# A two-layer decoder trunk: branch gates, branch outputs and their sum computed in feature blocks, with 19 unread identity matmuls at two places

## The edit

All gate columns and all branch outputs are computed in feature blocks. The first slab (C4) shrinks from 386 to 272 columns, eight further gate slabs of two or three blocks follow, and VectorE instead of ScalarE takes the gates out of PSUM; four sigmoids run on the stored gates. The weighted branch outputs are added with features on the partitions, so y goes to its high and low parts without transposes, in three pieces, and the output projection waits for the piece it reads. The 128 values of A are computed as a feature block and transposed by the new step `avT`; the 512 values of B move to two slabs of 256 columns in rows. GpSimd's folds are gone: the first norm adds eight blocks on TensorE, and in the other two VectorE folds once. The input x is loaded in three parts, the last one on the queue of the weights. `keep_busy` multiplies the identity with itself: 9 times ahead of the first weights, 6 and 4 times at the router, into banks that nobody reads. In layer 1 the step that turns x back into rows (`xrows`) moves ahead of slab C3, and the ring's place of a unit is counted from the last unit. The diff is cut to its core; empty lines and some context are left out.

```diff
@@ -43,36 +43,32 @@
 A0, B0, C0, G0 = 0, 768, 2304, 3856
 SW = 386
 SLABS = {
-    "C4": (3840, SW, [("g", 0, 1, "cg", 0), ("t", 0, 16, 370), ("t", 1, 16, 370)]),
+    "C4": (3840, GRANK + 2 * P, [("g", 0, 1, "cg", 0), ("f", 0, 2, "gates", 0)]),
     "C0": (C0, 384, [("f", 0, 2, "cq", 0), ("f", 2, 1, "ck", 0)]),
     "C1": (C0 + 384, 384, [("f", 0, 1, "ck", 1), ("t", 0, 128, 256), ("t", 1, 128, 256)]),
     "C2": (C0 + 768, 384, [("t", 0, 0, 384), ("t", 1, 0, 384)]),
     "C3": (C0 + 1152, 384, [("t", 0, 0, 384), ("t", 1, 0, 384)]),
     "A0": (A0, 384, [("f", 0, 2, "aq", 0), ("f", 2, 1, "aq", 2)]),
-    "A1": (A0 + 384, 384, [("f", 0, 1, "aq", 3), ("f", 1, 1, "ak", 0), ("t", 0, 256, 128), ("t", 1, 256, 128)]),
+    "A1": (A0 + 384, 384, [("f", 0, 1, "aq", 3), ("f", 1, 1, "ak", 0), ("f", 2, 1, "avf", 0)]),
     "B0": (B0, 384, [("f", 0, 2, "bq", 0), ("f", 2, 1, "bq", 2)]),
     "B1": (B0 + 384, 384, [("f", 0, 1, "bq", 3), ("f", 1, 2, "bk", 0)]),
-    "B2": (B0 + 768, 384, [("f", 0, 2, "bk", 2), ("t", 0, 256, 128), ("t", 1, 256, 128)]),
-    "B3": (B0 + 1152, 384, [("t", 0, 0, 384), ("t", 1, 0, 384)]),
+    "B2": (B0 + 768, 256, [("f", 0, 2, "bk", 2)]),
+    "B3": (B0 + 1024, 256, [("t", 0, 0, 256), ("t", 1, 0, 256)]),
+    "B4": (B0 + 1280, 256, [("t", 0, 0, 256), ("t", 1, 0, 256)]),
 }
-for _g in range(1, 8):
-    SLABS[f"G{_g}"] = (3840 + SW * _g, SW, [("t", 0, 0, SW), ("t", 1, 0, SW)])
-GATE0 = SW - GRANK
+GATE_BLOCKS = [(0, 2), (2, 3), (5, 3), (8, 3), (11, 3), (14, 3), (17, 3), (20, 2), (22, 2)]
+for _g, (_at, _n) in list(enumerate(GATE_BLOCKS))[1:]:
+    SLABS[f"G{_g}"] = (G0 + P * _at, P * _n, [("f", 2 * _b, min(2, _n - 2 * _b), "gates", _at + 2 * _b) for _b in range((_n + 1) // 2)])
 PIECES = {
-    "C4": [(0, GATE0, "gates", 0)],
     "C1": [(0, 256, "cv", 0)],
     "C2": [(0, 256, "cv", 256), (256, 128, "cr", 0)],
     "C3": [(0, 384, "cr", 128)],
-    "A1": [(0, 128, "av", 0)],
-    "B2": [(0, 128, "bv", 0)],
-    "B3": [(0, 384, "bv", 128)],
+    "B3": [(0, 256, "bv", 0)],
+    "B4": [(0, 256, "bv", 256)],
 }
-for _g in range(1, 8):
-    PIECES[f"G{_g}"] = [(0, SW, "gates", GATE0 + SW * (_g - 1))]
-
-WCOLS = [(0, 352), (352, 352), (704, 320)]
+
 OCOLS = [(0, 384), (384, 384), (768, 256)]
 FCOLS = [(384 * c, 384) for c in range(6)] + [(2304, 256), (2560, 256)]
 NF = len(FCOLS)
@@ -98,11 +94,11 @@
 def mixer_steps(l):
-    names = ["norm", "C4", "C0", "z", "C1", "bT", "C2", "C3"] + (["xrows"] if l else []) + ["kdT", "aT", "A0", "u", "A1", "oC", "swap",
-             "B0", "S0", "B1", "B2", "P0", "S1", "V0", "oCT", "B3", "G1", "P1", "S2", "V1", "G2", "G3",
-             "P2", "S3", "V2", "G4", "G5", "P3", "G6", "V3", "G7"]
+    names = ["norm", "C4", "C0", "z", "C1", "bT", "C2"] + (["xrows"] if l else []) + ["C3", "kdT", "aT", "A0", "u", "A1", "oC", "swap", "avT",
+             "B0", "S0", "B1", "B2", "B3", "P0", "S1", "V0", "oCT", "B4", "G1", "P1", "S2", "V1", "G2", "G3",
+             "P2", "S3", "V2", "G4", "G5", "P3", "G6", "V3", "G7", "G8"]
     out = [(n, 0) for n in names]
-    out += [("branch", n) for n in range(8)] + [("yT", 0), ("branch", 8), ("yT", 1)]
+    out += [("branch", n) for n in range(9)]
     return out + [("wo" if l else "wof", s) for s in range(3)]
@@ -169,8 +162,8 @@
-SQ_DONE = (2, 5, 6)
-SQ_BLOCKS = ((0,), (0,), (0, 4, 5, 6, 7))
+SQ_DONE = (2, 5, 7)
+SQ_BLOCKS = (tuple(range(KD)), (0, 1, 2, 6, 7), (0, 1, 4, 5, 6, 7))
@@ -456,7 +456,7 @@
-            return {"raw": raw, "hi": w_hi, "lo": w_lo}[part][:, n % RING, 0:size]
+            return {"raw": raw, "hi": w_hi, "lo": w_lo}[part][:, (n - UNITS0) % RING, 0:size]
@@ -562,6 +562,7 @@
+                    sp.dma_start(xf[:, 4:8, :], t["x"][:, 4:8, :]).then_inc(s_x[2], 16)
@@ -652,26 +653,6 @@
-            def fold(to, of, n):
-                return pool.tensor_tensor(xT[:, to:to + n, :], xT[:, to:to + n, :], xT[:, of:of + n, :], ALU.add)
-
-            for h in range(2):
-                pool.wait_ge(sq_done, h + 1)
-                link(fold(4 * h, 4 * h + 2, 2))
-                link(fold(4 * h, 4 * h + 1, 1))
-            fold(0, 4, 1).then_inc(sq_folded, 1)
-            pool.wait_ge(sq_done, SQ_DONE[0] + 2)
-            link(fold(0, 3, 3))
-            pool.wait_ge(sq_done, SQ_DONE[1])
-            link(fold(0, 6, 2))
-            link(fold(0, 1, 1))
-            fold(0, 2, 1).then_inc(sq_folded, 1)
-            for g in range(2):
-                proj_read(pool, FIRST[0, ("down", 0)][1] + g)
-            link(pool.tensor_tensor(xT[:, 0:4, :], xf[:, 0:4, :], xf[:, 0:4, :], ALU.mult))
-            link(fold(0, 2, 2))
-            fold(0, 1, 1).then_inc(sq_folded, 1)
-
@@ -766,8 +747,8 @@
-            act.dma_start(xf[:, 0:4, :], t["x"][:, 0:4, :]).then_inc(s_x[0], 16)
-            act.dma_start(xf[:, 4:8, :], t["x"][:, 4:8, :]).then_inc(s_x[1], 16)
+            for q in range(2):
+                act.dma_start(xf[:, 2 * q:2 * q + 2, :], t["x"][:, 2 * q:2 * q + 2, :]).then_inc(s_x[q], 16)
@@ -793,9 +774,10 @@
+                        act.wait_ge(s_x[1], 16)
-                        act.wait_ge(s_x[1], 16)
+                        act.wait_ge(s_x[2], 16)
@@ -809,6 +791,8 @@
+                        if h:
+                            input_squares(0, 4)
@@ -826,23 +810,34 @@
                         rows_square(2)
                         norm_root(3)
                     elif name in SLABS:
-                        if name == "G7":
-                            slab_read(act, l, "B2")
+                        if name in ("G6", "G7", "G8"):
+                            g = int(name[1]) - 1
+                            first = 0 if name == "G6" else GATE_BLOCKS[g][0]
+                            slab_read(act, l, f"G{g}")
+                            some = gates[:, first:sum(GATE_BLOCKS[g]), :]
+                            act.activation(some, some, ACT.Sigmoid).then_inc(gates_done, 1)
                         for b, bank in enumerate(SLABS[name][2]):
                             if bank[0] != "t":
                                 continue
                             projected(act, p + b)
                             tt = bank[1]
                             for c, w, dst, at in PIECES[name]:
-                                func = ACT.Silu if dst == "cr" else ACT.Sigmoid if name in ("G4", "G5", "G6", "G7") else ACT.Copy
+                                func = ACT.Silu if dst == "cr" else ACT.Copy
                                 ins = act.activation(buf[dst][:, tt, at:at + w], proj_bank(p + b)[:, c:c + w], func,
                                                      scale=nrm[:, 4, tt:tt + 1])
                             ins.then_inc(proj_free[(p + b) % BANKS], 1)
-                        if name == "G4":
-                            slab_read(act, l, "G3")
-                            for tt in range(TT):
-                                g = buf["gates"][:, tt, 0:GATE0 + 3 * SW]
-                                act.activation(g, g, ACT.Sigmoid)
+                    elif name == "avT":
+                        aux_filled(act, a)
+                        act.activation(buf["av"][:, :, :], aux_bank(a)[:, 0:T].rearrange("p (a b) -> p a b", a=TT), ACT.Copy
+                                       ).then_inc(aux_free[a % BANKS], 1)
+                    elif step == ("branch", 0):
+                        slab_read(act, l, "G8")
+                        some = gates[:, GATE_BLOCKS[8][0]:sum(GATE_BLOCKS[8]), :]
+                        act.activation(some, some, ACT.Sigmoid).then_inc(gates_done, 1)
+                    elif name == "branch" and i >= 6:
+                        k0, k1 = OCOLS[i - 6][0] // P, sum(OCOLS[i - 6]) // P
+                        act.wait_ge(y_ready, y_banks(l, i - 6))
+                        act.activation(hT_hi[:, k0:k1, :], xT[:, k0:k1, :], ACT.Copy).then_inc(y_hi_done, 1)
                     elif name == "z":
                         aux_filled(act, a)
@@ -882,12 +877,6 @@
-                    elif name == "yT":
-                        for g in range(2):
-                            aux_filled(act, a + g)
-                            k = 4 * i + 2 * g
-                            act.activation(hT_hi[:, k:k + 2, :], aux_bank(a + g).rearrange("p (a b) -> p a b", a=2),
-                                           ACT.Copy).then_inc(part_hi, 1)
@@ -1044,6 +1033,11 @@
+            def fold_squares(m, to, of, n):
+
+                dve.wait_ge(sq_done, SQ_DONE[m] - 1)
+                dve.tensor_tensor(xT[:, to:to + n, :], xT[:, to:to + n, :], xT[:, of:of + n, :], ALU.add).then_inc(sq_folded, 1)
+
@@ -1061,6 +1055,12 @@
+
+            def y_rest(l, s):
+
+                k0, k1 = OCOLS[s][0] // P, sum(OCOLS[s]) // P
+                dve.wait_ge(y_hi_done, 3 * l + s + 1)
+                dve.tensor_tensor(hT_lo[:, k0:k1, :], xT[:, k0:k1, :], hT_hi[:, k0:k1, :].bitcast(F32), ALU.subtract).then_inc(y_lo_done, 1)
@@ -1225,24 +1225,22 @@
```

(127 more changed lines are left out.)

## The program it belongs to

```python
def mixer_block(h, w_in, ...):
    (a_q, a_k, a_v, b_q, b_k, b_v, c_q, c_k, c_v, c_r, c_g, gates) = jnp.split(h @ w_in, split_idx, axis=-1)
    o_a = swa_sink_attention(a_q, a_k, a_v, sinks)     # 8 query heads, 2 key/value heads
    o_b = moba_attention(b_q, b_k, b_v)                # 8 heads
    ...                                                # o_c: gated linear attention
    g = jax.nn.sigmoid(gates).reshape(B, S, N_BRANCH, D_MODEL)
    y = g[:, :, 0] * (o_a @ w_branch_a) + g[:, :, 1] * (o_b @ w_branch_b) + g[:, :, 2] * (o_c @ w_branch_c)
    return y @ w_o

for l in range(DEPTH):
    x = x + mixer_block(rms_norm(x, norm1_g[l]), w_in[l], ...)
    h = rms_norm(x, norm2_g[l])
    x = x + (swiglu(h, ...) if l % 2 == 0 else moe_swiglu(h, ...))
return rms_norm(x, final_norm_g)
```

## The kernel as it stood

| what | value |
| --- | --- |
| time before, median of 3 runs | 1092.31 us (1089.91 to 1092.91) |
| time of the profiled execution | 1086.97 us |
| its span in the profile | 1085.2 us |
| TensorE busy | 1048.2 us, 97% |
| VectorE busy, ScalarE busy, GpSimd busy | 510.2, 410.1, 36.5 us |
| chain of waits: share of TensorE | 88% |
| start to start in the timeline: matmul of 352 columns in rows | 0.160 us |
| start to start in the timeline: matmul of 256 columns in feature blocks | 0.117 us |
| experts: from the first gather to the last expert matmul | 734 to 1074 us |

### One profiled run, no edit

The page is one execution under the profiler, slowest core; times in us unless marked ns, Lnnn a source line. Parts: engine busy times, 40 slices in busy tenths (PEclk is TensorE's granted clock), DMA queues, the critical chain, the costliest instruction groups (busy, mean ns, idle before and its releaser), DMA issues.

```text
span 1085.2 us, 20844 instructions
## 1 busy us (share of the span) xinstructions
PE 1048.2 (97%) x9115; PEld 862.5 (79%) x9115; DVE 510.2 (47%) x721; ACT 410.1 (38%) x642; POOL 36.5 (3%) x73
## 2 busy tenths in 40 slices
PE   3999999999999999999999999999999999999996
PEld 3999999999999999999999999895554563563552
DVE  5465765377666665475566554745111111111112
ACT  5563576534544344347455583351111011011012
POOL 6000000000200000010000000010000000000000
PEclk9999999999999999999999999998999999999999
DMA  6453445564656566645344447887999999999991
GB/s 226 136 159 116 146 124 157 149 191 150 200 178 187 154 205 203 191 150 174 117 127 138 146 144 250 304 335 248 391 401 398 402 403 398 401 405 398 400 366 41
DMA packets 126905, 255.31 MB, mean 235 GB/s; under 512 B 7361, under 2 KB 76001, under 8 KB 126818
## 3 DMA queue, kind: packets, MB, share of 16 engines
q1 hardware_dynamic: 125954, 251.89, 66.6%
q10 hardware_dynamic: 864, 2.11, 0.5%
HBM read 252.93 MB, written 1.05 MB: 234 GB/s over the span
## 4 chain that ended last, share of the span: by engine, by line
PE 88%; DMA 3%; DVE 3%; SPq 2%; ACT 2%; POOL 1%; issue 1%; DVEq 0%; ACTq 0%; POOLq 0%
PE ps L1577 32%; PE ps L1572 9%; PE ps L1574 9%; PE ps L1573 9%; PE ps L1566 9%; PE ps L1568 9%; PE ps L1567 9%; SPq L553 2%; DMA e_ring<-in_moe_w_down 1%; POOL xhat L656 1%; DMA raw<-in_w_o 1%; DMA raw<-in_w_in 1%; DVE w_lo L995 1%; ACT w_hi L709 1%; PE ps L1792 0%
## 5 line engine op out<-in xcount | busy, mean ns | idle before, releaser
L995 DVE TENSOR_TENSOR w_lo<-raw,w_hi 128x1536 fp32r<-128x1536 f32 (+3 forms) x149 | 250.0, 1700 | 148.2 <-ACT w_hi L709 148.1
L709 ACT ACTIVATE w_hi<-raw 128x1536 fp32r<-128x1536 f32 (+3 forms) x149 | 208.3, 1420 | 120.9 <-DMA raw<-in_w_in 50.4
L1577 PE MATMUL ps<-e_ring,xe 128*32 128x352 f32 (+2 forms) x2560 | 199.2, 461 | 0.0
L1577 PEld LDWEIGHTS ps<-e_ring,xe 128*32 128x32 f32 x2560 | 105.9, 110 | 82.9 <-issue 55.7
L1566 PE MATMUL ps<-w_hi,hT_hi 128*128 128x386 f32 (+4 forms) x496 | 161.9, 326 | 0.0
L1568 PE MATMUL ps<-w_hi,hT_lo 128*128 128x386 f32 (+4 forms) x496 | 161.6, 326 | 0.0
L1567 PE MATMUL ps<-w_lo,hT_hi 128*128 128x386 f32 (+4 forms) x496 | 161.4, 325 | 0.0
L1572 PE MATMUL ps<-hT_hi,w_hi 128*128 128x256 f32 (+1 forms) x352 | 102.9, 292 | 10.7 <-DVE hT_lo L1044 9.4
L1577 PE MATMUL ps<-e_ring,ehT 128*32 128x512 f32 x880 | 101.3, 593 | 0.8 <-DMA e_ring<-in_moe_w_down 0.8
L1572 PE MATMUL ps<-h_hi,w_hi 128*128 128x256 f32 x352 | 99.3, 282 | 0.0
L1574 PE MATMUL ps<-hT_hi,w_lo 128*128 128x256 f32 (+1 forms) x352 | 99.2, 282 | 0.0
(11 more groups left out here) (327 smaller groups left out, 1446.6 us busy)
## 6 DMA issues: line engine op xcount, KB each, us to landing
e_ring<-in_moe_w_gate SPq DMA_DIRECT2D x64, 704.0 KB, 12.0
e_ring<-in_moe_w_up SPq DMA_DIRECT2D x64, 704.0 KB, 12.3
e_ring<-in_moe_w_down SPq DMA_DIRECT2D x88, 512.0 KB, 11.9
raw<-in_w_in SPq DMA_DIRECT2D x40, 768.0 KB, 4.4
raw<-in_w_in SPq DMA_DIRECT2D x31, 772.0 KB, 4.3
raw<-in_ffn_w_gate SPq DMA_DIRECT2D x12, 768.0 KB, 4.5
raw<-in_ffn_w_up SPq DMA_DIRECT2D x12, 768.0 KB, 4.4
raw<-in_ffn_w_down SPq DMA_DIRECT2D x12, 768.0 KB, 4.5
```

The lines of the kernel that those rows point to most:

```text
L709: act.activation(slot(n, "hi", k), slot(n, "raw", k), ACT.Copy).then_inc(hi_done, 1)
L995: dve.tensor_tensor(slot(n, "lo", k), slot(n, "raw", k), slot(n, "hi", k).bitcast(F32), ALU.subtract).then_inc(lo_done, 1)
L1577: return pe.matmul(out, lhsT, rhs, start=start, stop=stop, skip_group_check=True)
```

## On the chip

The kernel now needs 0.88% less time.

| | before | changed |
| --- | --- | --- |
| time, median | 1091.11 us | 1080.38 us |
| range of the executions | 1089.62 to 1092.91 us | 1075.77 to 1086.16 us |
| span of the profiled execution | 1085.2 us | 1084.4 us |
| TensorE busy | 1048.2 us, 97% | 1057.7 us, 98% |

The ratio is 0.9912, with a 95% interval of 0.9884 to 0.9941: by the ratio about 9.6 us faster (the medians are 10.7 us apart), where 25 us were forecast. The changed kernel's executions lie 10 us apart, and the slower ones have the lower mean granted clock, from 0.990 (1075.77 us) down to 0.978 (1086.16 us). The profiled one is the slowest of them, while the profiled execution of the kernel before (1086.97 us) was faster than all that the table counts; so the traces are read for the places of gains and losses, and the times for their sum.

A forecast was written before the change was run, and what follows sets the result against it. Before the experts TensorE was taken to set the time: its work, waits and clock. Gains of 8.6 + 7 + 8 + 1.5 + 3 less 3 us of new waits gave 25 us: 1067 us, range 1057 to 1077.

The forecast's parts named there:

- The new waits: VectorE takes over evicting the gates and splitting y: 3 us of new waits allowed against the gains.
- strongest way to a slower end: VectorE, with gate evictions added, holds banks and weights back some 15 us a layer: 1097 us; slower given 0.04.
- Rows or blocks alone are worth nothing: TensorE's matmuls before the experts: 352 columns 0.160 us apart, 256 columns 0.117 us, the same per column; no gain.
- Narrow matmuls: Slabs A1 and B2 with B3 lose 128-column pieces: 4 times 2.5 us, less about 1.2 us for transposes, 8.6 us.
- The sum y: Before the output projections: y's 32 transposes and TensorE's 4.0 us of waits go, projection begins on ready blocks; about 7 us.
- The norms: Square sums no longer wait 8.0 us for GpSimd's folds, and the first slab is narrower; about 8 us.
- The identity: Identity matmuls keep TensorE at 2.4 GHz: 1.5 us at the start, 3 us at the router.

## Looking back

### Why the forecast of 25 us was right in some terms and wrong in its time

The main cause of the gap is an order of instructions on ScalarE. With the copy of y's high part moved behind the next weights' split, and nothing else altered, the kernel took 1065.29 us (ratio to the kernel before 0.9779, interval 0.9744 to 0.9815); the change as it was made took 1080.38 us (0.9912, interval 0.9884 to 0.9941). The two ratios are 0.0133 apart, 14.5 us, and the intervals do not meet. In what follows, a lead is by how much earlier a kernel starts the same piece of work than the kernel before.

**The new waits: the step that failed.** The forecast allowed 3 us for VectorE's added work and looked at how much work each engine has. It did not follow the order of the queues. VectorE waited for the high part of the next weights; on ScalarE that stood behind a copy of y that waited for VectorE's sum. Each turn took 7.04 us against 4.2 us of matmuls, TensorE stood still 3.5 us in the projection of layer 0 and 3.1 + 3.0 us in that of layer 1, and afterwards the granted clock was 0.59 and 0.50. In the changed kernel's profiled execution, its slowest, this costs 6.1 us in layer 0 and 8.1 in layer 1 beside the kernel with the copy moved: 14.2 us where 3 were allowed. Profiles of two other kernels with the same order of instructions (the change without its identity matmuls, and with GpSimd's folds put back) give 11.7 and 13.1 us. VectorE's amount of work, the forecast's strongest way to a slower end, was not the limit: the same operations, with ScalarE's two swapped, left 0.6 and 0.5 us of waits.

The Trainium skill says, on the page "TensorE: Matmul & The Clock Gate" in the section "Architectural detail: the array is 16× 32×32, not 1× 128×128", that ScalarE and VectorE work strictly first in, first out. The trace agrees: ScalarE sat idle 3.94 us in front of the copy, and the split behind it, whose weights the other order could take at 232.10, started at 236.49 (1.1 us of that is the greater lead which the other kernel had by then).

**Rows or blocks alone are worth nothing: not contradicted.** The forecast held that a column costs the same in either form, 0.160 us for 352 and 0.117 us for 256, and the changed kernel still starts matmuls of 256 columns 0.117 us apart. No run changed the form alone.

**Narrow matmuls, 8.6 us: right for A, worked out for B.** The forecast took 2.5 us for each of four slabs, less 1.2 us for the transposes of the values (8.8 us by these figures, 8.6 by the unrounded 2.46). Slab A1, which holds the values of A, went from 11.2 to 8.7 us, as long as A0. The lead of the changed kernel grows by 2.46 us across A1, and the transposed values cost 0.15 us a layer where 0.6 was allowed. For the values of B the 2.5 us a layer are an estimate from starts in the timeline: 48 matmuls of 0.110 us and 48 of 0.175 us gave way to 96 of 0.117 us. The 128-column matmuls of the kernel before start 0.110 us apart, nearly the 0.117 us of 256 columns. The Trainium skill gives, on the page "TensorE: Matmul & The Clock Gate" under "LDWEIGHTS (loading the stationary operand)", a weight load of columns / 1.2 ns, which by estimate is 107 ns for 128 columns; the trace's 0.110 us agrees.

**The sum y, 7 us: right once the chain is gone.** The forecast counted the 32 transposes of y and the 4.0 us of waits for it. With the copy later, the lead grows by 4.2 us in layer 0 and 3.7 in layer 1 between the transposes of C's output and the dense gate or, in layer 1, the last output projection. Within that stretch 2.4 us of gate work are caught up that the narrower first slab had put off; adding them, and taking off the 2.5 us of the narrow values of B, leaves 4.1 and 3.6 us, 7.7 together. As changed, the chain ate it.

**The norms, 8 us: too large.** The forecast counted the 8.0 us of waiting for GpSimd and not what took its place. At the start the lead came to 6.88 us in the changed kernel's profile, of which 2.4 is the gate work put off, so 4.5 us were gained, with 3.6 us of one-column matmuls in the way. The second norm lost 2.9 us: its sum went from one folded block to five, 2.29 us instead of 0.50 with the folds back, and the clock fell to 0.75 behind it. At the third norm the lead grows by 3.2 us, again with 2.4 us of put-off gate work in it, so 0.8 us were gained. Together that is 2.4 us where 8 were forecast; the profile with the copy moved gives 4.2. With GpSimd's folds put back, the kernel took 1085.76 us (0.9960, interval 0.9937 to 0.9983), some 5 us over the change as it was made, but the two intervals touch: what the removal of the folds is worth is not settled.

**The identity, 4.5 us: wrong.** The forecast had the 19 identity matmuls keep 2.4 GHz, for 1.5 us at the start and 3 at the router. Added to the kernel before by themselves they gave a ratio of 0.9989 (0.9969 to 1.0009), and the change without them 0.9922 (0.9894 to 0.9951), against 0.9912 with them. Where they held the clock at the router, the gather went from 7.1 to 3.8 us, but 1.4 us of that became a wait for ScalarE, so 1.9 us were left. In the changed kernel's profile the clock had fallen during the logits, before the identity began; the first six at the router then took 2.9 us instead of 1.6 and pushed the prefix sums back by about 1 us (a lead of 4.34 us at the logits, 2.44 behind the six, and 0.9 us of that went to the slower logits). From the first logit to the first expert it took 17.2 us so, against 14.8 in the profile without the identity: about what it gives with the clock held, it costs with the clock fallen. The Trainium skill says on the page "TensorE: Matmul & The Clock Gate", under "What's actually happening", that the number of matmuls at the low clock differs from run to run of one kernel. The executions agree: the changed kernel's four had mean granted clocks from 0.978 to 0.990.

That the kernel with the copy moved came out at 1065.29 us, near the 1067 us of the forecast, is partly chance: y and the narrow matmuls gave 17 us where 15.6 were forecast, and the start, the other norms and the router gave less. Its profiled execution also held the clock at the router, which the changed kernel's did not.

### What to carry to other kernels

Where work moves to two engines that feed each other, write down the order of their queues and follow one turn through both: an instruction that waits for the neighbour must not stand ahead of one that the neighbour waits for. A low busy share (VectorE 48%, ScalarE 37% here) tells nothing about that; a turn in the chain of waits that is longer than the matmuls of its step does. And a wait that is taken away is worth no more than what is left after its replacement has run, here a row of one-column matmuls.

### What the runs showed of the hardware

A record of a one-column matmul took about as long as a matmul of 256 columns: 32 records in 3.6 us, 0.11 us each, beside 0.117 us. The granted clock fell behind 2.3 us of them at the second norm (0.75 in the next 4 us) although TensorE was busy throughout. It fell there in all three profiles with 20 such records and in none of the three with four. It is no rule, though: behind 20 of them at the third norm of the kernel before, the clock stayed at 1.00. A wait of 3.5 us in the projection of layer 0 was likewise followed by a clock of 0.59, and the chain cost more (14.2 us) than its waits (9.6 us). Identity matmuls ahead of the first weights did not keep 2.4 GHz: with 1.63 and 1.98 us of waiting for the low part of x behind them, the clock was at 0.61 and 0.53 from 8 to 16 us.
